# Four places for split weight halves, an eight-slot raw ring, and small-expert results turned whole with VectorE adding the halves

**Profile.** How to read it: one execution, slowest core, us unless ns; L and a number is a source line. 1 busy time by engine, 2 the same in 40 slices (tenths; PEclk the granted TensorE clock), 3 DMA queues, 4 the chain that set the end, 5 groups by cost and what they waited for, 6 DMA issues and landing times.

```text
span 1523.8 us, 18075 instructions
## 1 busy us (share of the span) xinstructions
PE 1417.7 (93%) x6909; PEld 1143.9 (75%) x6909; DVE 1183.6 (78%) x1055; ACT 992.2 (65%) x992; POOL 44.7 (3%) x53
## 2 busy tenths in 40 slices
PE   7998999999897889999999999999999999999984
PEld 7856888887794778777777777877777877777773
DVE  6565555565657678888998998898998898898895
ACT  5454543344536557777777777777777777777773
POOL 1130000000002010000000000000000000000000
PEclk9989999999999889999999999999999999999998
DMA  7604455545450736999999999999999999999991
GB/s 281 228 0 152 176 196 183 189 167 193 143 174 1 290 111 233 373 386 381 364 368 355 369 381 369 373 371 379 344 375 381 377 362 372 360 365 382 384 382 42
DMA packets 184041, 430.99 MB, mean 283 GB/s; under 512 B 6780, under 2 KB 9892, under 8 KB 183956
## 3 DMA queue, kind: packets, MB, share of 16 engines
q1 hardware_dynamic: 182996, 426.82, 76.7%
q0 software_dynamic: 960, 3.05, 0.7%
HBM read 428.53 MB, written 1.05 MB: 282 GB/s over the span
## 4 chain that ended last, share of the span: by engine, by line
PE 61%; DVE 23%; issue 8%; ACT 7%; DMA 0%; SPq 0%; DVEq 0%; ACTq 0%
PE bank L1728 17%; PE bank L1730 16%; PE bank L1729 16%; DVE w_lo L1047 15%; ACT w_hi L602 5%; PE bank L2111 2%; PE bank L2112 2%; PE bank L1869 1%; PE bank L2082 1%; PE bank L1834 1%; PE bank L2157 1%; PE bank L2091 1%; DVE arena L1614 1%; DVE at_hi L1607 1%; PE bank L1849 1%
## 5 line engine op out<-in xcount | busy, mean ns | idle before, releaser
L1047 DVE TENSOR_TENSOR w_lo<-raw,w_hi 128x2048 fp32r<-128x2048 f32 (+1 forms) x401 | 902.5, 2277 | 180.6 <-ACT w_hi L602 147.3
L602 ACT ACTIVATE w_hi<-raw 128x2048 fp32r<-128x2048 f32 (+1 forms) x366 | 692.9, 1907 | 183.0 <-PE bank L1730 139.0
L1728 PE MATMUL bank<-w_hi,act_hi 128*128 128x512 f32 (+1 forms) x792 | 309.9, 391 | 7.5 <-DVE act_lo L1163 4.1
L1730 PE MATMUL bank<-w_hi,act_lo 128*128 128x512 f32 (+1 forms) x792 | 306.7, 387 | 0.0
L1729 PE MATMUL bank<-w_lo,act_hi 128*128 128x512 f32 (+1 forms) x792 | 306.3, 387 | 0.0
L2111 PE MATMUL bank<-w_hi,act_hi 128*128 128x512 f32 x448 | 182.6, 408 | 22.5 <-DVE w_lo L1047 21.5
L1728 PEld LDWEIGHTS bank<-w_hi,act_hi 128*128 128x128 f32 x792 | 150.4, 190 | 39.3 <-DVE act_lo L1163 5.0
L2112 PE MATMUL bank<-w_lo,act_hi 128*128 128x512 f32 x448 | 175.6, 392 | 0.0
L1730 PEld LDWEIGHTS bank<-w_hi,act_lo 128*128 128x128 f32 x792 | 150.2, 190 | 30.7
L1729 PEld LDWEIGHTS bank<-w_lo,act_hi 128*128 128x128 f32 x792 | 150.4, 190 | 29.1
L1728 PE MATMUL bank<-w_hi,at_hi 128*128 128x512 f32 (+1 forms) x344 | 136.4, 397 | 9.3 <-DVE w_lo L1047 7.9
(11 more groups left out here) (244 smaller groups left out, 1447.3 us busy)
## 6 DMA issues: line engine op xcount, KB each, us to landing
raw<-in_moe_w_gate_dram SPq DMA_DIRECT2D x111, 1024.0 KB, 7.3
raw<-in_moe_w_up_dram SPq DMA_DIRECT2D x110, 1024.0 KB, 7.9
raw<-in_moe_w_down_dram SPq DMA_DIRECT2D x110, 1024.0 KB, 6.4
raw<-in_ffn_w_gate_dram SPq DMA_DIRECT2D x14, 1024.0 KB, 5.0
raw<-in_ffn_w_up_dram SPq DMA_DIRECT2D x14, 1024.0 KB, 5.1
raw<-in_ffn_w_down_dram SPq DMA_DIRECT2D x14, 1024.0 KB, 4.9
raw<-in_b_w_in_dram SPq DMA_DIRECT2D x10, 1024.0 KB, 5.1
raw<-in_a_w_out_dram SPq DMA_DIRECT2D x4, 1024.0 KB, 6.5
```

What stands on the lines that cost most here:

```text
L602: nc.scalar.activation(w_hi[:, ring, :, 0:width], src[:, :, 0:width], ACT.Copy).then_inc(cut_hi, 1)
L1047: nc.vector.tensor_tensor(w_lo[:, ring, :, 0:width], raw_at(c, turns)[0][:, :, 0:width], w_hi[:, ring, :, 0:width].bitcast(F32), ALU.subtr ...
L1728: nc.tensor.matmul(o, l_hi, r_hi, start=start, stop=False)
L1730: return nc.tensor.matmul(o, l_lo, r_hi, start=False, stop=stop)
```

**Timings so far.**

| | us |
|---|---|
| median of 3 runs | 1517.05 (1516.64 to 1519.36) |
| profiled execution, its own time | 1525.84 |
| its span | 1523.8 |
| TensorE busy | 1417.7 (93%) |
| VectorE busy | 1183.6 (78%) |
| ScalarE busy | 992.2 (65%) |
| chain that ended last | TensorE 61%, VectorE 23%, issue 8%, ScalarE 7%, DMA 0% |

**Reference program.**

```python
def swiglu(h, wg, wu, wd):
    return (jax.nn.silu(h @ wg) * (h @ wu)) @ wd
...
    logits = jnp.einsum('td,de->te', t, w_router, preferred_element_type=jnp.float32)
    top_v, top_e = lax.top_k(logits, TOP_K)          # TOP_K = 2, N_EXPERTS = 8
    gate = jax.nn.softmax(top_v, axis=-1)
...
    def expert_block(args):
        idx, e = args
        xb = t[idx]
        return swiglu(xb, w_gate[e], w_up[e], w_down[e])   # 1024 x 3584, 1024 x 3584, 3584 x 1024
...
    y = jnp.zeros((T, D), jnp.float32).at[tok_p].add(yb.reshape(P, D).astype(jnp.float32) * g_p[:, None])
```

**Modification.**

`RAW_SLOTS` goes from 6 to 4 and `CUT_SLOTS` from 3 to 4. Four of the five `early` slots (all but the first) now join the raw ring once the experts run, which makes eight slots there; `place_of` says where each half lands and which half stood there before. The experts' cuts on ScalarE and VectorE are issued one half further ahead. `fold` goes: a small chunk's gate and up results are turned by plain transposes of 128 columns, and VectorE adds the two 64-column parts of each block with a sum (`add_parts`), after which ScalarE takes the SiLU from SBUF. The loops over the dense chunks are written out instead of looped on the device.

```diff
-RAW_SLOTS = 6
+RAW_SLOTS = 4
 EARLY = 5
-CUT_SLOTS = 3
+CUT_SLOTS = 4
...
+LATE_H = EARLY_H + EARLY
...
+        def place_of(h):
+            if h < EARLY_H:
+                return ("raw", h % RAW_SLOTS), h - RAW_SLOTS
+            if h < LATE_H:
+                return ("early", h - EARLY_H), None
+            k, n = divmod(h - LATE_H, RAW_SLOTS + EARLY - 1)
+            if n < RAW_SLOTS:
+                return ("raw", (MOE_H + n) % RAW_SLOTS), (MOE_H + n if k == 0 else h - (RAW_SLOTS + EARLY - 1))
+            return ("early", n - RAW_SLOTS + 1), h - (RAW_SLOTS + EARLY - 1)
...
         def _(sp):   # load(h, src)
+                last_here = place_of(h)[1]
+                dst, here, _ = raw_at(h)
+                if last_here is None:
                     sp.wait_ge(sub_lo, B_HEADS // 2)
+                elif last_here >= 0:
+                    sp.wait_ge(cut_lo, last_here + 1)
...
# ScalarE, position(r, i); cut_ahead(n) cuts half h + n (none beyond the round's end)
                 if i:
-                    cut(h + 2)
+                    cut_ahead(3)
...
-                cut(h + 3)
+                cut_ahead(4)
...
-                cut(h + 4)
-                cut(h + 5)
+                cut_ahead(5)
+                cut_ahead(6)
                 if kind == "S":
                     act.wait_ge(w_used, h + 4)
                     nc.scalar.activation(up_s, bank[UP][:, :], ACT.Copy).then_inc(up_copied, 1)
                 if i:
-                    cut(h + 6)
+                    cut_ahead(7)
                 if kind == "S":
-                    act.wait_ge(gate_turned, n_small + 1)
-                    nc.scalar.activation(sil_s, bank[6][:, 0:FT * SMALL].rearrange("p (f t) -> p f t", f=FT),
-                                         ACT.Silu).then_inc(sil_s_done, 1)
+                    act.wait_ge(gate_added, n_small + 1)
+                    nc.scalar.activation(sil_s, gate_sum, ACT.Silu).then_inc(sil_s_done, 1)
                 if i:
-                    cut(h + 7)
+                    cut_ahead(8)
...
# VectorE
+            def add_parts(dst, done):
+                parts = bank[6][:, :].rearrange("p (f x t) -> p f t x", f=FT, x=2)
+                nc.vector.reduce_sum(dst, parts, AX).then_inc(done, 1)
+            def small_gate(r, i):
+                dve.wait_ge(gate_turned, N_SEQ // 2 * r + N_SMALL[i] + 1)
+                add_parts(gate_sum, gate_added)
             def small_product(r, i):
-                dve.wait_ge(up_turned, N_SEQ // 2 * r + N_SMALL[i] + 1)
-                dve.wait_ge(sil_s_done, N_SEQ // 2 * r + N_SMALL[i] + 1)
-                nc.vector.tensor_tensor(hid_s, bank[6][:, FT * SMALL:2 * FT * SMALL].rearrange("p (f t) -> p f t", f=FT),
-                                        sil_s, ALU.mult).then_inc(hid_s_done, 1)
+                n = N_SEQ // 2 * r + N_SMALL[i] + 1
+                dve.wait_ge(up_turned, n)
+                add_parts(up_sum, up_added)
+                dve.wait_ge(up_added, n)
+                dve.wait_ge(sil_s_done, n)
+                nc.vector.tensor_tensor(hid_s, up_sum, sil_s, ALU.mult).then_inc(hid_s_done, 1)
...
# VectorE, position(r, i): the cuts are one further ahead as on ScalarE (3, 4, 5, 6, 7, 8), and
                 if i:
-                    cut(h + 6)
+                    cut_ahead(7)
+                if kind == "S":
+                    small_gate(r, i)
...
                 if i:
-                    cut(h + 7)
+                    cut_ahead(8)
...
# TensorE
-            def turn_small(src, at, done):
+            def turn_small(src, done):
                 for f in range(FT):
-                    last = nc.tensor.matmul(bank[6][:, at + f * SMALL:at + (f + 1) * SMALL], src[:, f * P:(f + 1) * P],
-                                            fold[:, :], start=True, stop=True)
+                    last = nc.tensor.transpose(bank[6][:, f * P:(f + 1) * P], src[:, f * P:(f + 1) * P], ident[:, :])
                 last.then_inc(done, 1)
             def turn_up(r, i):
-                pe.wait_ge(sil_s_done, N_SEQ // 2 * r + N_SMALL[i] + 1)
+                pe.wait_ge(gate_added, N_SEQ // 2 * r + N_SMALL[i] + 1)
                 pe.wait_ge(up_copied, N_SEQ // 2 * r + N_SMALL[i] + 1)
```

More of the change, by code:

```diff
@@ L163, in build_encoder @@
         ye_lo1 = sb("ye_lo1", [P, FT, P], F32R)
-        fold = sb("fold", [P, SMALL])
         over_i = sb("over_i", [P, 1], I32)
@@ L220, in build_encoder @@
         hid_s = small_parts[:, 3 * FCH:3 * FCH + FT * SMALL].rearrange("p (f t) -> p f t", f=FT)
+        gate_sum, up_sum = (small_parts[:, at:at + FT * SMALL].rearrange("p (f t) -> p f t", f=FT)
+                            for at in (2 * FCH + FT * SMALL, 3 * FCH + FT * SMALL))
         junk_end = raw[:, 0, :, :].rearrange("p a n -> p (a n)").rearrange("p (t d) -> p t d", t=TT)
@@ L295, in build_encoder @@
         pos_ps, routed, ordered = sem("pos_ps"), sem("routed"), sem("ordered")
-        folded = sem("folded")
         picked = {k: sem(f"picked_{k}") for k in "BS"}
@@ L304, in build_encoder @@
         up_copied, gate_turned, up_turned = sem("up_copied"), sem("gate_turned"), sem("up_turned")
+        gate_added, up_added = sem("gate_added"), sem("up_added")
         sil_s_done, hid_s_done = sem("sil_s_done"), sem("hid_s_done")
@@ L363, in by_dve, with raw_at @@
             return TURNS[s] + 1
[L365 to L374, removed]
+        def place_of(h):
[7 more added lines that the diff above has]
+            return ("early", n - RAW_SLOTS + 1), h - (RAW_SLOTS + EARLY - 1)
+        ALL_H = MOE_H + 2 * ROUND_H
+        landings = {}
+        for _h in range(ALL_H):
+            landings.setdefault(place_of(_h)[0], []).append(_h)
+        landing_no = {h: n + 1 for hs in landings.values() for n, h in enumerate(hs)}
+        def raw_at(h):
+            where, i = place_of(h)[0]
+            if where == "early":
+                return early[:, i, :, :], early_in[i], 16 * landing_no[h]
+            return raw[:, i, :, :], landed[i], 16 * landing_no[h]
         def spread_bank(i):
@@ L409, in _, with load @@
         def _(sp):
-            def load(h, c, src, view=None, moe=False):
-                if moe and isinstance(h, int) and EARLY_H <= h < EARLY_H + EARLY:
-                    i = h - EARLY_H
+            def load(h, src, view=None):
+                last_here = place_of(h)[1]
+                dst, here, _ = raw_at(h)
+                if last_here is None:
                     sp.wait_ge(sub_lo, B_HEADS // 2)
[L416 to L424, removed]
+                elif last_here >= 0:
+                    sp.wait_ge(cut_lo, last_here + 1)
                 if view is None:
@@ L429, in load, with load_cols, load_chunk, load_down @@
                 sp.dma_start(dst, src).then_inc(here, 16)
-            def load_cols(h, c, w, c0, width):
+            def load_cols(h, w, c0, width):
                 v = w.rearrange("(k p) f -> p k f", p=P)
                 for i in range(2):
-                    load(h + i, c + i, v[:, 4 * i:4 * i + 4, c0:c0 + width], width)
-            def load_chunk(h, c, w, j, moe=False, halves=range(2)):
+                    load(h + i, v[:, 4 * i:4 * i + 4, c0:c0 + width], width)
+            def load_chunk(h, w, j):
                 v = w.rearrange("(k p) (j f) -> j p k f", p=P, f=FCH)[j]
+                for i in range(2):
+                    load(h + i, v[:, 4 * i:4 * i + 4, :], FCH)
+            def load_down(h, w, j, halves=range(2)):
+                v = w.rearrange("(j q p) n -> j p q n", q=FT, p=P)[j]
                 for i in halves:
[L439 to L444, removed]
+                    load(h + i, v[:, 2 * i:2 * i + 2, :])
             def load_slab(s):
                 w, c0, width, _ = slabs[s]
-                load_cols(2 * s, 2 * s, w, c0, width)
+                load_cols(2 * s, w, c0, width)
             sp.dma_start(g_rows[0:8, :], mem_norm_g.rearrange("(c p) -> c p", p=P)).then_inc(gains_in, 16)
@@ L459, in _ @@
                 load_slab(s)
[L461 to L468, removed]
+            load_chunk(FFN_H, ffn_gate[0], 0)
+            load_chunk(FFN_H + 2, ffn_up[0], 0)
+            for j in range(1, NCH):
+                h = FFN_H - 2 + 6 * j
+                load_chunk(h, ffn_gate[0], j)
+                load_chunk(h + 2, ffn_up[0], j)
+                load_down(h + 4, ffn_down[0], j - 1)
+            load_down(FFN_H + 40, ffn_down[0], NCH - 1)
             for s in B_PROJ + B_OUT:
@@ L484, in expert_of, with gate, down @@
                     return ids[k]
-                def gate(i, halves=range(2)):
+                def gate(i):
                     kind, p, j = SEQ[i]
-                    load_chunk(gate_h(r, i), gate_h(r, i), moe_gate[0, expert_of(kind, p)], j, True, halves)
+                    load_chunk(gate_h(r, i), moe_gate[0, expert_of(kind, p)], j)
                 def up(i):
                     kind, p, j = SEQ[i]
```

(113 more changed lines are left out.)

1 line of the change is left out of this document (removed).

**Outcome.** Run time went up by 4.6%.

| | before | after |
|---|---|---|
| median | 1516.85 us (1514.05 to 1519.36, 4 runs) | 1586.24 us (1583.75 to 1589.53, 4 runs) |
| ratio to before | | 1.0459 (95%: 1.0429 to 1.0490) |
| profiled execution, its own time / span | 1525.84 / 1523.8 us | 1589.53 / 1587.5 us |

A forecast was written before the change was run, and what follows sets the result against it. VectorE's chain was taken to bound the expert stage: 35.8 us a pair against 33.9, 53 us over 28 pairs, less about 3 in the dense stage: 1517 + 50 = 1567, taken as 1564 us; range 1538 to 1580.

The forecast's parts named there:

- this round trip: Expert stage: ScalarE's SiLU waits for VectorE's gate sum, ahead of the cut VectorE needs next; about 2.35 us a pair.
- VectorE's sums: Expert stage: two added sums over 128x512 in PSUM a pair, 1.3 us on VectorE.
- TensorE's cheaper turns: Expert stage: a turn costs about 0.6 us instead of 1.0, removing 0.8 us of TensorE work a pair.
- The waits that were there before: Expert stage: a fourth place removes part of VectorE's 3.5 us of waits a pair; 2.2 stays in the sum.
- a round trip of 2.2 us: Behind the small product, already existing: VectorE sits 2.56 us before its next cut; more places cannot remove it.
- VectorE's chain is then 30.0 + 1.3 + 2.2 + 2.35 = 35.8 us a pair: Expert stage: work, sums, old and new round trip against 33.9 before; 1.9 us more, times 28 pairs 53 us.
- The 3 us expected back in the dense stage: Dense stage, before the experts: the fourth place may give back about 3 us.
- the 3 us for filled stalls: Final total: 1567 taken as 1564 us, as some stalls are filled by scattered additions.
- if the round trip were hidden: Expert stage: work between the two cuts hides SiLU's round trip; DMA's pace, 33.0 us a pair, about 1495 us; faster 0.10.

**Why the prediction was wrong in size and right in kind.**

The forecast was slower, 1564 us (1538 to 1580); measured were 1586.24 us. The direction and the main cost that it named held; one term was missing from its sum.

What sets the pace is VectorE's own sequence: its work in a pair of chunks (one of a 128-row expert, one of a 64-row expert, 12 halves; there are 28 pairs) plus the waits that program order forces on it. The table counts it from the cuts in 640 to 1420 us (780 us divided by cuts, times 12; VectorE's busy time and its waits for ScalarE's cuts divided in the same way). The ratio is to the kernel before on the same chip.

| kernel | median us | ratio | us a pair | VectorE busy | its waits for cuts |
|---|---|---|---|---|---|
| before | 1516.85 | 1 | 33.9 | 30.0 | 3.5 |
| new places and rings only | 1474.34 | 0.9712 | 32.3 | 29.7 | 2.2 |
| the same with a 0.06 us step of VectorE ahead of SiLU | 1536.14 | 1.0124 | 34.5 | 29.9 | 4.5 |
| sums and transposes only, three places | 1573.01 | 1.0355 | 35.9 | 31.2 | 4.3 |
| whole change | 1586.24 | 1.0459 | 36.4 | 31.2 | 5.0 |
| whole change, SiLU one instruction later | 1510.99 | 0.9939 | 33.7 | 31.1 | 2.3 |
| whole change, TensorE kept busy | 1563.79 | 1.0298 | 35.5 | 31.2 | 4.2 |
| whole change, both | 1506.85 | 0.9925 | 33.5 | 31.1 | 2.2 |

**The main cause: ScalarE's SiLU waits for VectorE's sum and stands ahead of the cut that VectorE needs next.** Shown twice. With nothing but the SiLU put one instruction later, behind that cut, the changed kernel took 1510.99 us instead of 1586.24. With nothing but a one-column clear on VectorE that the SiLU must wait for, the kernel with the new places went from 1474.34 to 1536.14 us. VectorE stands 2.29 us at this place in a pair. The prediction had this round trip at 2.35 us a pair; by the times it cost 2.0 us (57 us in all, between the two kernels in which TensorE is kept busy) to 2.2 us (the one-column clear).

The Trainium skill, "PSUM — Partial Sum Buffer" (Engine vs sequencer instructions), says that the queues of ScalarE and VectorE are strictly first in, first out. By that rule an instruction that waits holds all behind it, and the trace agrees: ScalarE stood 3.77 us ahead of the SiLU and cut nothing, and with the SiLU behind the cut it made that cut 3.66 us before the SiLU.

By the ratios the whole change adds up like this: the new places and rings take 2.9% off, the sums and transposes add 2.3% (measured with the SiLU moved), the round trip 3.7% (with TensorE kept busy), and TensorE's slow clock 1.6%. That is 4.7%, against 4.6% measured.

**VectorE's sums, predicted at 1.3 us a pair:** right. Its work rose from 29.7 to 31.1 us a pair between the kernel with the new places alone and the changed one with the SiLU moved, and the time from 1474.34 to 1510.99 us, 1.3 us a pair. A sum took 683 ns, and a read of the same size in PSUM in the kernel before 684.

**TensorE's cheaper turns, about 0.8 us a pair:** right as work (0.6 us a turn instead of 1.0). No run times them alone; TensorE then waited about 4 us a pair (93.1 us in 23 waits), so no gain from them is to be expected.

**The waits that were there before.** The prediction let the fourth place and the eight-slot ring take VectorE's waits from 3.5 to 2.2 us a pair and kept a round trip of 2.2 us, though the one wait that it showed was 2.56. With the new places alone the waits were 2.2 us a pair, and the time fell by 2.9% (ratio 0.9712).

**The step that failed: "VectorE's chain is then 30.0 + 1.3 + 2.2 + 2.35 = 35.8 us a pair".** Measured were 36.4. The sum took TensorE's release of places as always early enough, and put what the new order does to TensorE at nothing. But TensorE stood idle for 4.11 us, waiting for the lower parts of the small chunk's product. Its granted clock then stood at 0.50, its next matmuls came 0.43 us apart instead of 0.23, and so the down halves' places were released late. VectorE stood another 0.66 us for a cut that had waited for such a place. With 26 idle transposes ahead of that wait the stage's clock stayed at 0.99, VectorE's waits fell from 5.0 to 4.2 us a pair and the time to 1563.79 us. The missing term is therefore about 22 us (24 by the ratios).

The same term shows from the other side: with the sums and transposes on the old three places the stage's clock was 1.00 and the time 1573.01 us, so that the new places, a gain of 2.9% alone, made the kernel 1.0% slower on top of the sums. Why they gather TensorE's idle time into one long wait was not tried by a run.

The pair of 35.5 us with TensorE kept busy lies near the 35.8 of the sum. That the 1563.79 us of that kernel lie beside the 1564 of the forecast is partly luck. The 3 us expected back in the dense stage do not show (TensorE is busy 158.69 and 158.80 us of the same 165 us), and the 3 us for filled stalls are too small for these runs to tell.

**The way to a faster kernel:** the prediction said that if the round trip were hidden, the DMA's pace of 381 GB/s, 33.0 us a pair, would set the time, about 1495 us. It named the right hinge and a wrong limit. The kernel with the new places alone moved 389 GB/s over 780 us, at 32.3 us a pair. With the round trip gone the changed kernel came to 1510.99 us, 33.7 us a pair, of which VectorE's work, sums included, was 31.1 and its waits for cuts 2.3: VectorE set that pace too.

What stays open is a fixed share of the clock in the 75 us that moving the SiLU gave back. It depends on the order: with the round trip standing, a level clock was worth 22 us, and with the SiLU moved first it brought 1510.99 to 1506.85 us, within the spread.

**What to carry to other kernels.**

When two engines pass a stream of tiles between them, count the round trips in program order: an instruction of the first engine that waits for the second and stands ahead of the tile that the second needs next makes each wait for the other in turn, and the deeper ring here did not help against it. Put such an instruction behind the next tile; here one exchange of neighbours was worth 75 us. Work moved off an engine that waits anyway onto the one that sets the pace costs its full duration. Time every part of a bundled change alone and beside the others: here one part was a gain of 2.9% alone and a loss of 1.0% on top of the rest.

**What was not expected of the hardware.**

A wait on TensorE, which did not set the pace, cost time through the clock: behind a wait of 4.11 us the granted clock stood at 0.50, as in each of 21 pairs, for 3 to 7 us, and adding 3 us of useless transposes a pair, which themselves ran at 1.00, took 22 us off the kernel. DMA from HBM held 389 GB/s over 780 us with a share of 1.04, so a share of 1.01 at 372 GB/s in the kernel before had not been a limit.
